# Moving four of a mixer's sixteen modulation steps ahead of its retention

## The chip, the cores and the metric

The kernel runs on one core of a Trainium2 chip. The metric is the device time of one execution in microseconds (us), taken as the median of several runs. Five engines work side by side and meet through semaphores: TensorE (PE in the rows; its weight loads are PEld), VectorE (DVE), ScalarE (ACT), GpSimd (POOL) and SyncE (SP), which here only issues loads.

## The reference, cut to what matters

Two models run one after the other on 256 tokens of width 1024. The first has two layers of feed-forward, mixer, feed-forward. The mixer is what the change touches:

```
proj = h @ w_in                       # rq rk rv rg | fq fk fv ff | gate_r gate_f
ret  = retention_chunkwise(rope(rq), rope(rk), rv)      # 4 heads of 128
y_ret = (silu(rg) * norm(ret) * ret_norm) @ w_o_ret
fox  = forgetting_attention(fq, fk, fv, log_f)          # 8 heads of 64, causal softmax
y_fox = fox @ w_o_fox
out  = (sigmoid(gate_r) * y_ret + sigmoid(gate_f) * y_fox) @ w_out
```

The second model needs, long before it starts, a modulation that depends on none of this:

```
mod = silu(c) @ w_ada_2[l] + b_ada_2[l]      # l = 0, 1; w_ada_2[l] is 1024 x 6144
```

It is taken in groups `(l, g)` of 2048 columns. A group is 8 weight parts of 128 x 2048 fp32, 1 MB each. Each of the two mixers carries two groups, so 16 parts; the other two groups lie elsewhere and are not touched.

## The kernel before, in words

Each engine has its own instruction stream, written out by hand in the order in which it runs, with waits between the streams. `pe_mix`, `act_mix`, `dve_mix` and `sp_mix` are one mixer on PE, ACT, DVE and SP.

**Weights.** All big weights go through one ring of four 1 MB buffers, `RAW` (`NRAW = 4`), in the order in which PE plans their use. SP issues the load of a part as soon as the part four places earlier has left its buffer. A part of `w_in` leaves it when ACT and DVE have split it into a high and a low half (`HI` on line 313, `LO` on lines 327 and 329), about two parts ahead of PE. A modulation part is read by PE straight from the ring (line 845), so it leaves when PE has used it. `load_chunks` (line 354) is the issue.

**The modulation as filler.** `pe_ada` is a generator: each `next(fill)` does one part, called a step here, W0 to W15: four matmuls of 32 x 512 into bank 5 that wait for that part's load. `dve_ada` and `act_ada` are its counterparts and are advanced at matching places. After a group's eighth step DVE adds the bias (line 883). ACT then stores the result (line 870) and issues the next group's bias load (line 861), where there is one. The first step of the second group, W8, must find bank 5 empty, so it waits for that addition.

**The mixer's order on PE.** Projections rq, rk, rv, fv, ff, fq, fk, rg, each two parts of `w_in` and 48 matmuls of 128 x 512 over two token tiles; the transposes of fq stand between fk and rg, those of fk (line 432) behind rg. Then the retention loop, `h` = 0 to 4 (lines 994 to 1007), with one step in each `h`: W0 to W4. Then the attention's loop, `i` = 0 to 10: scores of the pair of heads `i` (lines 1037 to 1044), then `fills(i)` steps (two at `i` = 0 and 1, otherwise one), then the transposes of pair `i - 1` (line 1056), then its predecessor's product with the values (line 1068). W5 to W15 lie at `i` = 0 to 8. Around them DVE takes each pair's maxima (line 1356), ACT the exponentials (line 1189); the transposed pairs are copied to one buffer, by ACT (line 1196) and DVE (line 1363) in turn. From `i` = 7 on (`SPLIT_FROM`) ACT and DVE put one split of the next projection's weights ahead of that work in each `i`. Then the gate projections gr and gf and the output projections follow.

Of the kernel before, what the change touches and what calls it, by code (L numbers as in the profile page):

```python
# [127 lines left out]
def build(nc, A, out, consts, decay, known):  # L128

    with ExitStack() as ctx:  # L130
# [233 lines left out]
        def pe_bank(q, name, rot):  # L364
            b = bank[name] = rot.take()
            return b
# [27 lines left out]
        def pe_proj(e, q, name, w, c0, ncol, xh, xl, tiles, banks, gain=None):  # L394
            if ncol > 256:
                pe_gemm(e, q, name, w, 0, 4, c0, ncol, xh[:, 0:4, :], xl[:, 0:4, :], tiles, banks, True, False, gain)
                pe_gemm(e, q, name, w, 4, 4, c0, ncol, xh[:, 4:8, :], xl[:, 4:8, :], tiles, banks, False, True, gain)
            else:
                pe_gemm(e, q, name, w, 0, 8, c0, ncol, xh, xl, tiles, banks, True, True, gain)
# [27 lines left out]
        def pe_turn(e, q, name, srcs, rot):  # L427

            b = pe_bank(q, name, rot)
            pe_free(q, b)  # L430
            for k, s in enumerate(srcs):
                x = e.matmul(PS[b][:, k * P:k * P + P], s, ident, start=True, stop=True, is_transpose=True)  # L432
            x.then_inc(*pe.up(name))
            return b
# [8 lines left out]
        def blocks(src, n=4, at=0):  # L443
            return [src[:, (at + k) * P:(at + k + 1) * P] for k in range(n)]
# [389 lines left out]
        def pe_ada(e, q, s, groups):  # L834
            for l, g in groups:
                b = 5
                for k in range(8):
                    for m in plan(f"ada {l}{g}{k}", ("w_ada_2", l), k, 1, 2048 * g, 2048, None, whole=True):
                        n = parts[m][0]
                        q.wait_ge(raw_in[n % NRAW].handle, 16 * (n // NRAW + 1))  # L840
                        q.wait_ge(*dve.at("c silu"))
                        if k == 0:
                            pe_free(q, b)
                        for j in range(4):
                            x = e.matmul(PS[b][32 * j:32 * j + 32, :], CS[:, k, :], RAW[:, n % NRAW, 512 * j:512 * j + 512],
                                         start=k == 0, stop=k == 7)
                        x.then_inc(*pe.up(f"used {m}"))
                    yield
                pe.also(f"ada {l}{g}")
                freed[b] = [(dve, f"mod {l}{g}")]  # L850
# [41 lines left out]

        SPLIT_FROM = {"mix0": 7, "mix1": 7, "qa": 30, "qb": 0}

        def fills(i):
            return 2 if i < 2 else 1

# [21 lines left out]
        def pe_mix(e, q, l):  # L919
            s, w, gain = f"mix{l}", ("w_in", l), 2 + l  # L920
            rot = rots[s]
            fill = pe_ada(e, q, s, M_FILL[l])
# [6 lines left out]
            def project(name, ncol=512):  # L929
                bb = [pe_bank(q, f"{s} {name} {t}", rot) for t in range(2)]  # L930
                if name == "rq":
                    pe_by_tile(e, q, f"{s} rq", w, OFF[name], XTh, XTl, [0, 1], bb,
                               lambda t: q.wait_ge(*dve.at(f"{s} xT {t}1 lo")), gain, second)
                else:
                    pe_proj(e, q, f"{s} {name}", w, OFF[name], ncol, XTh, XTl, [0, 1], bb, gain)
                for t in range(2):
                    freed[bb[t]] = [(dve, f"{s} {name} out {t}")] if name in ("rq", "rk") else \
                        [(act, f"{s} {name} out {t}")]
# [22 lines left out]
            def turn(name):  # L961
                for t in range(2):
                    if name in ("rq", "rk"):
                        q.wait_ge(*pool.at(f"{s} {name} rope {t}"))
                    else:
                        q.wait_ge(*act.at(f"{s} {name} out {t}"))
                    b = pe_turn(e, q, f"{s} {name}T {t}", blocks(m_tok[t]), rot)
                    freed[b] = [(act, f"{s} {name}T {t} in")]
# [9 lines left out]
            turn_narrow()  # L978
            project("fk")
            turn("fq")  # L980
            project("rg")
            turn("fk")
            rot = Banks([4, 0, 1, 2, 3])

# [40 lines left out]
            for i in range(11):  # L1025
                pair = (2 * i, 2 * i + 1)
                if i < 8:
# [3 lines left out]
                    for u in pair:  # L1031
                        h = u % 8
# [5 lines left out]
                    for u in pair:  # L1038
                        h, B = u % 8, PS[bank[f"{s} qk {u}"]]
# [7 lines left out]
                for _ in range(fills(i)):  # L1047
                    next(fill, None)
# [11 lines left out]
                if 0 <= i - 2 < 8:  # L1060
                    for u in (2 * i - 4, 2 * i - 3):
                        t, h = u // 8, u % 8
# [51 lines left out]
        def act_mix(e, q, l):  # L1114
            s = f"mix{l}"
            fill = act_ada(e, q, s, M_FILL[l], m_stage, lambda t: [act.at(f"{s} sq {t}")])
# [47 lines left out]
            for t in range(2):  # L1164
                e1, e2 = m_lf[:, 24 * t + 8:24 * t + 16], m_lf[:, 24 * t + 16:24 * t + 24]
                q.wait_ge(*dve.at(f"{s} ff one {t}"))
                e.activation(e2, e1, ACT.Ln).then_inc(*act.up(f"{s} ff ln {t}"))
            for h in range(5):
                next(fill, None)

            def ret_keep(t):
# [60 lines left out]
        def dve_mix(e, q, l):  # L1232
            s = f"mix{l}"
            fill = dve_ada(e, q, s, M_FILL[l], m_stage)
# [55 lines left out]
            def decay_spread(t):  # L1290
                z, _, e2 = (m_lf[:, 24 * t + 8 * i:24 * t + 8 * i + 8] for i in range(3))
                q.wait_ge(*dve.at(f"{s} ff min {t}"))
                q.wait_ge(*act.at(f"{s} ff ln {t}"))
                e.tensor_tensor(z, z, e2, ALU.subtract).then_inc(*dve.up())
                q.wait_ge(*dve.last())

                if t == 0:
                    e.tensor_copy(lfB[:, 0, :, :], z.unsqueeze(2).to_broadcast([P, 8, P])).then_inc(*dve.up())
                e.tensor_tensor((lfM, lfB[:, 1, :, :])[t], z.unsqueeze(2).to_broadcast([P, 8, P]),
                                C["below"].unsqueeze(1).to_broadcast([P, 8, P]), ALU.add).then_inc(*dve.up(f"{s} lfB {t}"))  # L1300
            for h in range(5):
                if h < 4:
                    p, b = m_p[h % 3], bank[f"{s} ret {h}"]
                    q.wait_ge(*pe.at(f"{s} ret {h}"))
                    if h == 3:
                        q.wait_ge(*pe.at(f"{s} ret out 0"))
                    e.tensor_tensor(p[:, 0:256], PS[b][:, 0:256], dec[:, h, :, :].rearrange("p b c -> p (b c)"),
                                    ALU.mult).then_inc(*dve.up())
                    e.tensor_tensor(p[:, 256:384], PS[b][:, 256:384], dec[:, h, 0, :], ALU.mult).then_inc(
                        *dve.up(f"{s} decayed {h}"))  # L1310

                if h == 0:
                    decay_one(0)
                    decay_one(1)
                if h in (1, 2):
                    decay_spread(h - 1)
                next(fill, None)
# [30 lines left out]
            for i in range(11):  # L1348
                for _ in range(fills(i)):
                    next(fill, None)  # L1350
# [2271 lines left out]
```

## Time and profile before

| what | us |
|---|---|
| median of 3 runs (lowest, highest) | 2440.7 (2438.46, 2447.58) |
| the profiled execution | 2435.61 |
| its span, first to last instruction | 2433.8 |
| mixer 0, from its last projection's end to the end of its attention loop | about 284 to 336 |
| mixer 1, the same | about 892 to 943 |

Times in rows count from the span's start. In a timeline row stand start, duration, engine, line, operation, out<-in and count; brackets hold idle time before it and what ended that. A DMA row's engine is the queue that issues it.

### The profile page before, as it was taken

The numbers are of one execution on the slowest core, as the hardware profiler recorded it, in microseconds if no ns is written. First come the engines' busy times: TensorE is split into PE (matmuls) and PEld (weight loads), VectorE is DVE, ScalarE is ACT, GpSimd is POOL, SyncE is SP. The second block draws the span as 40 slices with busy tenths as digits, with TensorE's granted clock in tenths as the row PEclk, the third lists the DMA queues.
The fourth block names the chain that finished last, engine by engine and source line by source line (L and its number), as shares of the span: only waits on it lengthen the run. The fifth ranks groups of instructions, "written<-read, shape, count | busy, mean of one in ns | idle before, by whom it ended". The sixth has DMA issues, their size and how long they took to land. (4 is left out here: it accounts for less than half of the span.)

```text
span 2433.8 us, 29399 instructions
## 1 busy us (share of the span) xinstructions
PE 2293.8 (94%) x11510; PEld 1821.5 (75%) x11510; DVE 1640.3 (67%) x2432; ACT 1324.6 (54%) x2024; POOL 243.6 (10%) x214
## 2 busy tenths in 40 slices
PE   8999999999999999999999988999988997999996
PEld 7888777788888876878876675787766855788782
DVE  5557456655655745665564777898997467899995
ACT  6555444655555545455534723777763352687870
POOL 0001000000000100000003710111114000111110
PEclk9999999999999999999999998999999998999998
DMA  7766675576676667558641037999993344799995
GB/s 276 259 224 193 221 280 173 176 256 218 214 259 225 196 222 275 173 185 312 232 143 38 1 139 282 374 374 362 354 339 121 123 139 156 279 361 355 349 370 201
DMA packets 177123, 573.78 MB, mean 236 GB/s; under 512 B 20037, under 2 KB 28677, under 8 KB 145232
## 3 DMA queue, kind: packets, MB, share of 16 engines
q1 hardware_dynamic: 152544, 501.93, 58.5%
q10 hardware_dynamic: 13776, 51.58, 5.4%
q0 software_dynamic: 10656, 18.29, 2.1%
q8 instruction: 95, 1.56, 0.3%
q14 instruction: 52, 0.43, 0.1%
HBM read 538.69 MB, written 53.58 MB: 243 GB/s over the span
## 5 line engine op out<-in xcount | busy, mean ns | idle before, releaser
L327 DVE TENSOR_TENSOR LO<-RAW,HI 128x1024 fp32r<-128x1024 f32 x558 | 658.8, 1221 | 204.1 <-ACT HI L313 202.6
L313 ACT ACTIVATE HI<-RAW 128x1024 fp32r<-128x1024 f32 x558 | 569.7, 1055 | 368.6 <-PE PS L387 192.1
L385 PE MATMUL PS<-HI,FR 128*128 128x512 f32 (+1 forms) x1776 | 689.1, 388 | 22.1 <-DVE FR L462 7.3
L387 PE MATMUL PS<-HI,FR 128*128 128x512 f32 (+1 forms) x1776 | 680.9, 383 | 0.0
L386 PE MATMUL PS<-LO,FR 128*128 128x512 f32 (+1 forms) x1776 | 680.4, 383 | 0.0
L313 ACT ACTIVATE HI<-RAW,SM 128x512 fp32r<-128x512 f32 (+2 forms) x576 | 360.2, 681 | 258.9 <-PE PS L387 157.0
L329 DVE SCALAR_TENSOR_TENSOR LO<-RAW,SM,HI 128x512 fp32r<-128x512 f32 (+2 forms) x576 | 378.9, 709 | 169.2 <-ACT HI L313 168.6
L385 PEld LDWEIGHTS PS<-HI,FR 128*128 128x128 f32 x1776 | 335.7, 189 | 95.2 <-DVE LO L327 12.9
L387 PEld LDWEIGHTS PS<-HI,FR 128*128 128x128 f32 x1776 | 335.3, 189 | 66.2
L386 PEld LDWEIGHTS PS<-LO,FR 128*128 128x128 f32 x1776 | 335.7, 189 | 62.2
L458 ACT ACTIVATE FR<-PS 128x512 fp32r<-128x512 f32 x224 | 122.5, 586 | 207.3 <-PE PS L432 195.7
L462 DVE TENSOR_TENSOR FR<-PS,FR 128x512 fp32r<-128x512 f32 x224 | 144.0, 675 | 132.5 <-ACT FR L458 132.4
L432 PEld LDWEIGHTS PS<-CN,SC 128*128 128x128 f32 x904 | 111.7, 164 | 52.1 <-DVE SC L3430 11.7
L432 PE MATMUL PS<-CN,SC 128*128 128x128 f32 x904 | 128.3, 278 | 22.6 <-DVE SC L3430 6.4
L415 PE MATMUL PS<-HI,FR 128*128 128x512 f32 x336 | 135.7, 404 | 12.7 <-DVE FR L462 9.4
L416 PE MATMUL PS<-LO,FR 128*128 128x512 f32 x336 | 132.9, 395 | 0.0
L417 PE MATMUL PS<-HI,FR 128*128 128x512 f32 x336 | 132.7, 395 | 0.0
L2538 PE MATMUL PS<-HI,FR 128*128 128x512 f32 x256 | 104.9, 410 | 9.7 <-DVE LO L327 9.7
L660 PE MATMUL PS<-HI,FR 128*128 128x512 f32 x288 | 112.1, 389 | 0.0
L658 PE MATMUL PS<-HI,FR 128*128 128x512 f32 x288 | 112.1, 389 | 0.0
L659 PE MATMUL PS<-LO,FR 128*128 128x512 f32 x288 | 112.1, 389 | 0.0
L2540 PE MATMUL PS<-HI,FR 128*128 128x512 f32 x256 | 100.2, 391 | 0.0
(381 smaller groups left out, 2422.3 us busy)
## 6 DMA issues: line engine op xcount, KB each, us to landing
RAW<-in_w_ffn_in SPq DMA_DIRECT2D x88, 1024.0 KB, 5.2
RAW<-in_w_gate SPq DMA_DIRECT2D x68, 1024.0 KB, 7.5
RAW<-in_w_up SPq DMA_DIRECT2D x68, 1024.0 KB, 7.2
RAW<-in_w_down SPq DMA_DIRECT2D x64, 1024.0 KB, 7.2
RAW<-in_w_ada SPq DMA_DIRECT2D x48, 1024.0 KB, 5.8
RAW<-in_w_ffn_out SPq DMA_DIRECT2D x44, 1024.0 KB, 5.0
RAW<-in_w_in SPq DMA_DIRECT2D x44, 1024.0 KB, 5.2
YD<-CN ACTq DMA_DIRECT2D x32, 1024.0 KB, 6.5
```

The lines of the kernel that those rows point to most:

```text
L313: e.activation(HI[:, i % NSPLIT, c], raw_of(j)[:, c], ACT.Copy, scale=1.0 if g is None else g).then_inc(*hi_done.up())
L327: e.tensor_tensor(LO[:, i % NSPLIT, c], raw_of(j)[:, c], hi, ALU.subtract).then_inc(*lo_done.up())
L329: e.scalar_tensor_tensor(LO[:, i % NSPLIT, c], raw_of(j)[:, c], g, hi, ALU.mult, ALU.subtract).then_inc(*lo_done.up())
L385: e.matmul(o, h, hi[:, j, :], start=first and k + j == 0, stop=False)
L386: e.matmul(o, h, lo[:, j, :], start=False, stop=False)
L387: x = e.matmul(o, ll, hi[:, j, :], start=False, stop=end)
L415: e.matmul(o, h, hi[:, j, :], start=r == 0, stop=False)
L416: e.matmul(o, h, lo[:, j, :], start=False, stop=False)
L417: x = e.matmul(o, ll, hi[:, j, :], start=False, stop=r == 7)
L432: x = e.matmul(PS[b][:, k * P:k * P + P], s, ident, start=True, stop=True, is_transpose=True)
L458: e.activation(dst, turned(name, m), ACT.Copy).then_inc(*act.up(f"{name} hi"))
L462: e.tensor_tensor(dst, turned(name, m), hi.bitcast(F32), ALU.subtract).then_inc(*dve.up(f"{name} lo"))
```

## The change

In both mixers the first four steps are taken out of the retention and attention loops: `LEAD = 4`. PE does W0 and W1 between the transposes of fq and the projection rg, W2 and W3 between rg and the transposes of fk. The loops are not changed otherwise, so the retention's five places now do W4 to W8, the attention's places W9 to W15, and those run out at `i` = 4. `act_mix` and `dve_mix` advance their generators by four as well, so the bias addition and the stores come earlier in their streams. The ring's order follows PE's: the parts W0 and W1 stand ahead of rg's two parts.

```diff
+        LEAD = 4
+
...
             project("fk")
             turn("fq")
+            for _ in range(LEAD // 2):
+                next(fill)
             project("rg")
+            for _ in range(LEAD // 2):
+                next(fill)
             turn("fk")
...
-            for h in range(5):
+            for h in range(LEAD + 5):
                 next(fill, None)
...
+            for _ in range(LEAD):
+                next(fill)
             for h in range(5):
                 if h < 4:
                     p, b = m_p[h % 3], bank[f"{s} ret {h}"]
```

The three places are `pe_mix`, `act_mix` and `dve_mix`, in this order. In the changed kernel the lines of the loops have numbers higher by 6 to 8.

PE, end of the projection rg and first heads of the retention in mixer 0, before (line 432 is the transposes of fk, line 845 a step, 994 and 995 the scores of a head):

```order
L387 MATMUL PS<-HI,FR 128x512
L432 MATMUL PS<-CN,SC 128x128 x8
L994 MATMUL PS<-SC 128x256
L995 MATMUL PS<-SC 128x128
L845 MATMUL PS<-RAW,CS 32x512 x4
```

The same place after:

```order
L387 MATMUL PS<-HI,FR 128x512
L845 MATMUL PS<-RAW,CS 32x512 x8
L432 MATMUL PS<-CN,SC 128x128 x8
L1000 MATMUL PS<-SC 128x256
L1001 MATMUL PS<-SC 128x128
L845 MATMUL PS<-RAW,CS 32x512 x4
```

Two steps (x8) now stand between rg's last matmul and the transposes; the step in the first head is W4 in place of W0.

PE, the attention's loop from `i` = 7 to its end, before (1037 to 1044 scores, 1056 transposes of a pair, 1068 products, 432 the transposes of the finished first tile):

```order
L1037 MATMUL PS<-SC 128x256 x2
L1043 MATMUL PS<-CN,SC 128x256
L1044 MATMUL PS<-CN,SC 128x128
L1043 MATMUL PS<-CN,SC 128x256
L1044 MATMUL PS<-CN,SC 128x128
L845 MATMUL PS<-RAW,CS 32x512 x4
L1056 MATMUL PS<-CN,SC 128x128 x4
L1068 MATMUL PS<-SC 128x64 x4
L432 MATMUL PS<-CN,SC 128x128 x4
L845 MATMUL PS<-RAW,CS 32x512 x4
L1056 MATMUL PS<-CN,SC 128x128 x4
L1068 MATMUL PS<-SC 128x64 x8
```

The same place after:

```order
L1043 MATMUL PS<-SC 128x256 x2
L1049 MATMUL PS<-CN,SC 128x256
L1050 MATMUL PS<-CN,SC 128x128
L1049 MATMUL PS<-CN,SC 128x256
L1050 MATMUL PS<-CN,SC 128x128
L1062 MATMUL PS<-CN,SC 128x128 x4
L1074 MATMUL PS<-SC 128x64 x4
L432 MATMUL PS<-CN,SC 128x128 x4
L1062 MATMUL PS<-CN,SC 128x128 x4
L1074 MATMUL PS<-SC 128x64 x8
```

The two steps at `i` = 7 and 8 are gone, as are those at `i` = 5 and 6.

ACT, from the bias load of the first group to the second pair's exponentials, before:

```order
L861 DMA HB<-in_b_ada 4x512 x2
L1189 ACT_TABLE_LOAD
L1189 ACTIVATE SC,SM<-PS,SM 128x128 x2
L1174 ACTIVATE SC<-PS 128x512
L870 DMA MOD<-HB 4x512 x2
L861 DMA HB<-in_b_ada 4x512 x2
L1189 ACTIVATE SC,SM<-PS,SM 128x128 x2
```

The same place after:

```order
L861 DMA HB<-in_b_ada 4x512 x2
L870 DMA MOD<-HB 4x512 x2
L861 DMA HB<-in_b_ada 4x512 x2
L1195 ACT_TABLE_LOAD
L1195 ACTIVATE SC,SM<-PS,SM 128x128 x2
L1180 ACTIVATE SC<-PS 128x512
L1195 ACTIVATE SC,SM<-PS,SM 128x128 x2
```

The first group's store and the second group's bias load moved from behind the first pair's exponentials to ahead of the table load for them.

## Rows read from the trace of the kernel before

**Rows 1.** Page: busy time, share of the span and instructions of each engine.

```profile
PE 2293.8 (94%) x11510; PEld 1821.5 (75%) x11510; DVE 1640.3 (67%) x2432; ACT 1324.6 (54%) x2024; POOL 243.6 (10%) x214
```

**Rows 2.** Windows: length, busy PE, PEld, DVE, ACT, POOL, clock, DMA share, GB/s.

```profile
261.50:272.70 11.20, 11.20 (x52) 9.23 (x52) 7.70 (x16) 5.92 (x9) 0.00 (x0) 1.00 0.53 187
272.70:285.30 12.60, 12.60 (x65) 10.65 (x64) 0.23 (x1) 3.57 (x7) 0.00 (x0) 1.00 0.25 83
296.40:304.80 8.40, 6.46 (x54) 2.58 (x50) 4.44 (x10) 1.82 (x6) 2.26 (x2) 1.00 1.01 395
```

**Rows 3.** Timeline of PE, mixer 0, retention and attention loops.

```profile
284.46 1.04 PE L432 MATMUL PS<-CN,SC 128*128 128x128 f32 x8
...
286.09 1.07 PE L845 MATMUL PS<-RAW,CS 128*32 128x512 f32 x8
287.08 0.70 PE L994 MATMUL PS<-SC 128*128 128x256 f32 x2
...
301.05 1.06 PE L845 MATMUL PS<-RAW,CS 128*32 128x512 f32 x8 [0.51 <-DMA RAW<-in_w_ada]
303.54 1.06 PE L845 MATMUL PS<-RAW,CS 128*32 128x512 f32 x8 [1.43 <-DMA RAW<-in_w_ada]
...
309.38 0.49 PE L1037 MATMUL PS<-SC 64*128 64x128 f32 x4 [1.09 <-ACT SC L1189]
...
323.15 1.06 PE L845 MATMUL PS<-RAW,CS 128*32 128x512 f32 x8
...
334.71 1.59 PE L1068 MATMUL PS<-SC 128*128 128x64 f32 x8 [1.64 <-DVE SC L1363]
```

**Rows 4.** Timeline of SP's queue, mixer 0; and the page's load times.

```profile
256.20 0.35 SPq L354 DMA_DIRECT2D RAW<-in_w_ada  x1
264.30 0.35 SPq L354 DMA_DIRECT2D RAW<-in_w_ada  x1
287.21 0.33 SPq L354 DMA_DIRECT2D RAW<-in_w_ada  x1
...
RAW<-in_w_in SPq DMA_DIRECT2D x44, 1024.0 KB, 5.2
```

**Rows 5.** Timeline of ACT, first group's store and the next bias load.

```profile
302.91 1.05 ACTq L870 DMA_DIRECT2D MOD<-HB  x2
304.00 1.08 ACTq L861 DMA_DIRECT2D HB<-in_b_ada  x2
```

**Rows 6.** Timelines of DVE and ACT, end of the attention's loop, mixer 0.

```profile
325.75 0.69 DVE L1363 COPY SC<-PS 128x512 f32<-128x512 f32 x1 [2.07 <-PE PS L1068]
...
328.61 0.74 DVE L1356 TENSOR_REDUCE SM<-PS 128x1 f32<-128x256 f32 x2
...
329.53 0.47 ACT L1189 ACTIVATE SC<-PS,SM 128x256 f32<-128x256 f32 x1
...
330.30 0.60 ACT L1196 ACTIVATE SC<-PS 128x512 f32<-128x512 f32 x1 [0.22 <-PE PS L1068]
...
332.64 1.41 DVE L329 SCALAR_TENSOR_TENSOR LO<-RAW,SM,HI 128x512 fp32r<-128x512 f32 x2 [0.53 <-ACT HI L313]
333.97 0.68 DVE L1363 COPY SC<-PS 128x512 f32<-128x512 f32 x1
```

**Rows 7.** Windows of PE behind the loop: length, busy, granted clock, DMA, GB/s.

```profile
335.00:336.00 1.00, 1.00 (x8) 0.58 1.05 410
336.00:337.00 1.00, 1.00 (x4) 0.50 1.05 406
338.00:339.00 1.00, 1.00 (x5) 0.72 0.81 295
```

**Rows 8.** Timeline of PE, the waits in mixer 1's attention loop.

```profile
910.59 1.07 PE L845 MATMUL PS<-RAW,CS 128*32 128x512 f32 x8 [1.40 <-DMA RAW<-in_w_ada]
...
916.15 0.49 PE L1037 MATMUL PS<-SC 64*128 64x128 f32 x4 [0.73 <-ACT SC L1189]
...
941.48 1.10 PE L1068 MATMUL PS<-SC 128*128 128x64 f32 x8 [1.64 <-DVE SC L1363]
```

## The prediction, made before the changed kernel ran

> **What bounds the kernel now.** I read the page's busy shares first: PE is busy in 94% of the span, no other engine in more than 75% [rows 1]. So work moved on PE costs its full time wherever PE has no gap, and is free only where it fills one. The next view is the windows around the moved steps. While fk and rg are projected, PE is busy in all 11.2 and all 12.6 us [rows 2]: no gap to fill there. DMA idles instead, with a share of 0.25 in the second window [rows 2]. At the front of the attention's loop it is the reverse: PE is busy in 6.46 of 8.40 us, and DMA runs at 395 GB/s with a share of 1.01 [rows 2]. The timeline names the gaps. Steps W7 and W8 wait 0.51 and 1.43 us for their weights, the fourth pair's scores wait 1.09 for ACT, and the last product waits 1.64 for a copy by DVE [rows 3]. That is all the waiting on PE that the timeline puts down to anyone between the last projection and the end of this loop, 4.7 us. In mixer 1 the same places show 1.40, 0.73 and 1.64, or 3.8 us [rows 8]. All waits in both loops come to 8.4 us, 0.35% of the time, so a gain that a measurement of this kernel can tell from no change (about 0.5%, 12.2 us) would need these waits and more.
>
> **What is moved.** A step takes PE from 286.09 to 287.08, 0.99 us [rows 3]. Per mixer, four steps enter the projections, where nothing hides them: the retention starts 4 × 0.99 = 3.96 us later. Four steps leave the attention's loop, at i = 5 to 8. The question is how much of 3.96 the loop gives back.
>
> **Does the insertion disturb the projections?** The ring now holds W0 and W1 ahead of rg's two parts, so these are loaded two places later, where before W0 and W1 were issued: at 256.20 and 264.30 [rows 4]. A w_in load lands 5.2 us after its issue [rows 4], so at 261.4 and 269.5. PE now wants rg at about 274.7 (the fk projection ends at 272.7 [rows 2], then two steps), its second half 5.5 us after that, so there are over 10 us for either split. I cost this at nothing; the cover is those 10 us, and if a load took that much longer, PE would wait the excess. W2 and W3 are issued when W0 and W1 are used, near 274.6, with 12 us to land. SP is moved past nothing else.
>
> **The front of the attention's loop.** The ring holds four parts. Before, W0 to W3 lie in it when the retention starts, and loading restarts with W4, issued at 287.21, 0.13 us after W0's use ended at 287.08 [rows 3, 4]. From there loads run back to back: W7 is read when it lands, at 301.05, W8 at 303.54, a pace of 2.49 us per part [rows 3]. After, W2 to W5 lie in the ring and loading restarts with W6, once W2 is used. W2 follows rg, whose end at 284.46 moves by two steps, so W2's use ends at 284.46 + 3 × 0.99 = 287.43, against 287.08: the restart comes 0.35 us later, although the retention starts 3.96 us later. So the fifth part after the restart, now W10, lands at 303.54 + 0.35 = 303.89, W11 at 306.38, W12 at 308.87. The loop's first two places read W9 to W12, so W12 ends at 308.87 + 0.99 = 309.86, where W8 ended at 304.53: **+5.33 us**, of which 3.96 is the moved work and 1.37 is added waiting. Without any wait for weights W12 would end at 304.53 - 0.51 - 1.43 + 3.96 = 306.55, or +2.02, and that is the lower bound of this term. Above, a pace 10% slower for the six parts from W6 adds 1.5.
>
> Two things ride along. ACT now stores the first group and issues the next bias load (1.05 + 1.08 us [rows 5]) before the table load for the exponentials. That delays the first pair's exponentials by about 2 us, but PE wants them only behind W12, so the wait for weights covers it; without that cover up to 2.1 us would show. DVE's bias addition comes behind the last retention scores, and W8 waits for it with bank 5, behind ACT's bias load, which has some 5 us to land. A late one would hold W8, but PE's wait for W12 is longer than that delay, unless it passes 2.5 us.
>
> **The middle.** From W8's end at 304.53 to the end of the seventh pair's scores at 323.15 is 18.62 us before [rows 3], with four steps in it. After, W13 to W15 are left: -0.99. The wait of 1.09 goes, since the fourth pair's scores now find ACT ahead; DVE's chain to the gated second tile starts later, and I put 0.4 us of new wait on it, between nothing and 1.09. So the scores end at 309.86 + 18.62 - 0.99 - 0.69 = 326.79, **+3.64** over before. In mixer 1 the wait is 0.73 [rows 8], so 0.33 goes and the lag is +4.00.
>
> **The tail.** Before, the last product starts at 334.71, 11.56 us after those scores [rows 3]. Three steps leave this stretch, 2.97 us, and PE alone would be ready 11.56 - 1.64 - 2.97 = 6.95 us after the scores. But the last wait is on a chain of ACT and DVE. It starts with the copy at 325.75, released by PE's product, which comes 0.99 earlier without the step at i = 6. From there DVE has its scaling, one split of weights and the maxima at 328.61 in a row; ACT's second exponential starts at 329.53; the copy at 330.30 waited 0.22 for PE, which goes; then a transposed half, a split on ACT, its low half on DVE at 332.64, and the copy at 333.97 that PE waits for [rows 6]. All of it stays, so the chain ends 0.99 + 0.22 = 1.21 earlier: 10.35 us after the scores, and PE waits 3.40 instead of 1.64. The lag at the last product is +3.64 - 1.21 = **+2.43** in mixer 0 and +4.00 - 1.21 = **+2.79** in mixer 1. Bounds: PE alone gives 3.40 less, nothing gained on the chain 1.21 more.
>
> **The clock.** Right behind this wait the granted clock is half, 1.2 GHz, for some 3 us: 0.58, 0.50, 0.50 (337 to 338 reads like 336 to 337) and 0.72 [rows 7]. The matmuls there lose 0.42 + 0.50 + 0.50 + 0.28 = 1.70 us. The wait gets longer, so I keep this fall, and its price, as it is. What follows is bound by PE, so the lag reaches the end.
>
> Of the Trainium skill, "TensorE: Matmul & The Clock Gate", section "HAM oscillation — how this bites in real kernels", speaks against the change: gaps between bursts of matmuls cost twice, once as a wait and again as half clock afterwards, so work that fills gaps should stay there. Here the one gap of 1.64 us is followed by such a fall, and those of 0.51 and 1.43 us are not [rows 3, 7], so the trace agrees in part; by that rule longer gaps in both places would add falls at 1.70 us each.
>
> **The sum.** +2.43 + 2.79 = +5.2 us. The profiled execution took 2435.61, so 2440.8 on that footing. It lies 5.1 below the median of the runs shown; on the median's footing the forecast is 2440.7 + 5.2 = 2445.9, rounded to **2446**.
>
> **Rivals.**
> (a) The weights come in time after all, since four more are loaded in DMA's idle stretch before the loops. Then the front is at its lower bound, 3.31 less per mixer: 5.2 - 6.6 = -1.4, so 2439. If the tail's chain yields as well, 3.40 less per mixer, it is -8.2, so 2432.5. For it: DMA's share of 0.25 around rg [rows 2]. Against: the ring holds no more than four parts, and the restart moves by only 0.35 us.
> (b) Slower. TensorE's clock falls at the front too, where PE's waits grow from 1.94 to 309.86 - 306.55 = 3.31 us, and stays down longer behind the tail. Each further fall costs 1.70. One further per mixer gives 2446 + 3.4 = 2449.5, two 2452.7; from there it is slower by over 0.5%. For it: the fall behind 1.64 us of waiting [rows 7]. Against: no fall behind W8's wait, with two steps of PE work between the waits there.
> (c) The moved steps are free where they go, because PE's busy time hides slack: -7.9 + 5.2 = -2.7, so 2438. Against: the full windows [rows 2].
>
> **How the numbers follow.** The forecast, with its bounds on front, middle and tail: 0.60, from 2441 to 2450. (a) 0.18, of which 0.05 for the lower figure. (b) 0.14, of which 0.06 over the bound. (c) 0.05. Something unnamed 0.03. The range leaves out the far ends of (a) and (b): 2437 to 2452. Faster by over 0.5% (under 2428.5) none of the cases reaches: 0.02. Slower by over 0.5% (over 2452.9): 0.06. Within: 0.92.
>
> **What would show it.** In the changed kernel's timeline: the retention starts some 4 us later with PE full up to there; rg's parts never wait; W10 to W12 wait for their loads, W12 some 5.3 us behind where W8 was, relative to the end of fq's transposes; the scores at i = 6 end 3.6 us behind; the last product waits over 3 us for DVE's copy; one fall of the clock per mixer. I am wrong if W12 does not wait for its load, if the copy before the last product is there early, or if PE waits for rg's weights.

## The result, and the profile after

| | before | after |
|---|---|---|
| median (lowest to highest, runs), us | 2442.28 (2436.94 to 2448.5, 10) | 2449.77 (2441.8 to 2452.95, 10) |
| ratio to before | | 1.0028, 95% interval 1.0016 to 1.0039 |
| the profiled execution, its span, us | 2435.61, 2433.8 | 2449.91, 2448.1 |

The changed kernel is slower by 4 to 9.5 us. That is inside the forecast range and inside 0.5%, but 3.8 us above the forecast of 2446. Of these 3.8 us, 1.6 are the reference: the three runs that the forecast stood on had a median of 2440.7, the ten here 2442.28. As a difference between the kernels, 5.2 us was forecast and 7.5 measured.

Times of different kernels are compared within a mixer. "Rel" is the time since that mixer's fq transposes began (272.67 and 880.33 before, 272.35 and 885.18 after). "The landmark behind the branches" is the first matmul on `w_out`, on line 385, which waits 1.41 us in every kernel here: everything a mixer loses up to there is in its rel. Mixer 0, first before, then after:

```profile
366.56 0.50 PE L385 MATMUL PS<-HI,FR 128*128 128x512 f32 x1 [1.41 <-DVE FR L462]
```

```profile
369.83 0.50 PE L385 MATMUL PS<-HI,FR 128*128 128x512 f32 x1 [1.41 <-DVE FR L462]
```

"i" is the place in the attention's loop, "the last product" the last of the products with the values.

The page's first line answers [rows 1]; the shares are unchanged:

```profile
PE 2303.9 (94%) x11510; PEld 1828.3 (75%) x11510; DVE 1641.7 (67%) x2432; ACT 1323.1 (54%) x2024; POOL 241.6 (10%) x214
```

The timeline of PE in mixer 0 answers [rows 3] (columns as there); the last two rows are mixer 1's and answer [rows 8]:

```profile
288.13 1.09 PE L432 MATMUL PS<-CN,SC 128*128 128x128 f32 x8
...
300.16 1.06 PE L845 MATMUL PS<-RAW,CS 128*32 128x512 f32 x8 [0.88 <-DVE HB L883]
...
305.55 1.06 PE L845 MATMUL PS<-RAW,CS 128*32 128x512 f32 x8 [0.34 <-DMA RAW<-in_w_ada]
308.30 1.94 PE L845 MATMUL PS<-RAW,CS 128*32 128x512 f32 x8 [1.68 <-DMA RAW<-in_w_ada]
...
326.79 0.60 PE L1062 MATMUL PS<-CN,SC 128*128 128x128 f32 x4
...
337.15 1.97 PE L1074 MATMUL PS<-SC 128*128 128x64 f32 x8 [2.65 <-DVE SC L1371]
...
921.28 1.06 PE L845 MATMUL PS<-RAW,CS 128*32 128x512 f32 x8 [2.25 <-DMA RAW<-in_w_ada]
...
950.20 1.97 PE L1074 MATMUL PS<-SC 128*128 128x64 f32 x8 [2.65 <-DVE SC L1371]
```

The transposes of fk, with which I count the start of the retention, begin at rel 15.78 (288.13), 3.99 later than before. W8 has a new wait of 0.88. W11 and W12 wait for their loads, the last product for DVE's copy: 2.65 where before had 1.64. Two durations are nearly doubled, W12's 1.94 and the last product's 1.97. The windows of PE say why (length, busy, granted clock, DMA share, GB/s). Here is the front of the loop, then the stretch behind it, mixer 0:

```profile
307.00:308.00 1.00, 0.00 (x0) 1.00 1.00 418
308.00:309.00 1.00, 0.70 (x4) 0.60 1.01 426
309.00:310.00 1.00, 1.00 (x8) 0.50 1.09 442
310.00:311.00 1.00, 1.00 (x8) 0.50 0.97 393
311.00:312.00 1.00, 1.00 (x8) 0.70 0.96 401
```

```profile
336.00:337.00 1.00, 0.00 (x0) 0.50 0.00 0
337.00:338.00 1.00, 0.84 (x4) 0.50 0.39 41
338.00:339.00 1.00, 1.00 (x7) 0.50 0.80 240
...
341.00:342.00 1.00, 1.00 (x3) 0.50 0.71 170
342.00:343.00 1.00, 1.00 (x5) 0.84 1.04 408
```

At the front the clock is at 1.2 GHz behind the wait for W12. Before, it was whole behind the wait for W8, of 1.43:

```profile
304.00:305.00 1.00, 1.00 (x12) 1.00 1.05 442
```

At the tail the clock falls within the longer wait, and the matmuls then run at half clock for five windows (339 to 341 read like 338), where before it was some 3 us. Busy share times the missing clock, summed over the windows, is 1.58 (front) + 2.58 us (tail) of matmul time in mixer 0, against 1.70 in [rows 7]. In mixer 1 the same sums are 1.70 + 3.26, against 1.71.

Where the time went, from landmarks:

| lag of after behind before, us | mixer 0 | mixer 1 |
|---|---|---|
| start of the retention | 3.99 | 3.99 |
| start of the last product (rel 64.80 and 65.02, before 62.04 and 61.15) | 2.76 | 3.87 |
| landmark behind the branches (97.48 and 98.32, before 93.89 and 93.01) | 3.59 | 5.31 |

The sum is 8.9 us. The two profiled executions lie 14.3 us apart; the other 5.4 arise where the change does nothing, for instance a clock fall of 1.71 us in the next feed-forward, behind a wait of 2.16 us that both kernels have. The ten times of the kernel before differ by 11.6 us among themselves, so from here on the landmarks carry the argument. They come from one execution of each kernel.

### The profile page after: what moved, and what is told of

It is laid out like the page before. It is cut to its first block and busy times, and to the rows that moved or that the text cites. A ratio compares the mean times of both kernels' runs of the same rounds, so it can differ in the third digit from the quotient of the medians.

```text
span 2448.1 us, 29401 instructions
## 1 busy us (share of the span) xinstructions
PE 2303.9 (94%) x11510; PEld 1828.3 (75%) x11510; DVE 1641.7 (67%) x2432; ACT 1323.1 (54%) x2024; POOL 241.6 (10%) x214
```

## Experiments

**1. Are the loads of the weights what holds the front?** Both kernels, with modulation parts that load half their columns and read them twice. The modulation's values are therefore others.

```diff
-                e.dma_start(raw, chunk_ap(n)).then_inc(*raw_in[n % NRAW].up(by=16))
+                src = chunk_ap(n)
+                if chunks[n][0][0] == "w_ada_2" and first_part(n) in light:
+                    raw, src = raw[:, :, 0:1024], src[:, :, 0:1024]
+                e.dma_start(raw, src).then_inc(*raw_in[n % NRAW].up(by=16))
...
+                        if s in SPLIT_FROM and s.startswith("mix"):
+                            light.add(m)
...
-                            ... RAW[:, n % NRAW, 512 * j:512 * j + 512],
+                            ... RAW[:, n % NRAW, 512 * (j % 2):512 * (j % 2) + 512] if m in light else
+                                RAW[:, n % NRAW, 512 * j:512 * j + 512],
```

> The changed kernel, but of every modulation part in the mixers only half of the columns is loaded (0.5 MB), and a step reads that half twice: the modulation is not the reference's, the work on PE is the same. Theory (the front of the attention's loop waits for loads): W9 to W12 no longer wait for a load, so W12 ends about 3 us earlier against the start of the retention (2.0 us of waits and 0.9 of half clock in mixer 0, 2.25 and 0.8 in mixer 1), the fall of the clock at the front goes, the wait of over 2.5 us before the last product stays. About 6 us less in all. Rival (ACT, delayed by the earlier store and bias load, holds the front): W11 and W12 still start late and the front gives under 1 us.

> The kernel before with the same half loads (the modulation is not the reference's). Theory: the waits of W7 and W8 go (1.94 us in mixer 0, 1.40 in mixer 1), part of it comes back as a longer wait of the fourth pair's scores for ACT. Against it the changed kernel with half loads should still lag by 1 to 2 us per mixer at the last product, since the moved steps are paid ahead of the retention and the tail does not give them back. Rival (loads were the whole cost): with half loads both kernels reach the last product at the same time, within 0.5 us.

PE in the changed kernel with half loads, mixer 0 (lines are 7 higher):

```profile
309.39 1.07 PE L851 MATMUL PS<-RAW,CS 128*32 128x512 f32 x8 [0.51 <-DMA RAW<-in_w_ada]
312.81 0.49 PE L1050 MATMUL PS<-SC 64*128 64x128 f32 x4 [1.15 <-ACT SC L1202]
335.71 1.10 PE L1081 MATMUL PS<-SC 128*128 128x64 f32 x8 [2.65 <-DVE SC L1378]
```

W12 ends 3.17 us earlier in mixer 0 and the clock stays up at the front in both mixers. But the fourth pair's scores now wait 1.15 for ACT, and the last product comes at rel 62.97 and 62.96. That is no more than 0.4 to 0.8 ahead of the same order with full loads and no fall at the front (experiment 2: 63.79, 63.36). In the kernel before, half loads took the waits of W7 and W8 away and put others in their place, and in mixer 1 the last product stayed at rel 61.15 to the hundredth:

```profile
304.35 1.06 PE L851 MATMUL PS<-RAW,CS 128*32 128x512 f32 x8 [0.91 <-DVE HB L890]
310.69 0.49 PE L1044 MATMUL PS<-SC 64*128 64x128 f32 x4 [1.65 <-ACT SC L1196]
337.22 1.10 PE L1075 MATMUL PS<-SC 128*128 128x64 f32 x8 [1.64 <-DVE SC L1370]
```

In mixer 0 of that run the last product came later than before, at rel 62.65 against 62.04: the clock fell at the front, behind the wait of 1.65 for ACT.

```profile
312.00:313.00 1.00, 1.00 (x6) 0.50 0.03 12
```

So at the front two chains run side by side, loads and ACT with DVE, and the waits for one cover the other. The loads are worth less than a microsecond of the way to the last product there, and a fall can follow the wait for either chain. Nor are they the whole cost of the change: in mixer 1, where neither half-load kernel falls at the front, the changed one still lags by 1.81 at the last product (62.96 against 61.15). (The totals of 2430.81 and 2416.53 us are no measure: with another modulation the second model does other work, 11410 matmul instructions in all in place of 11510.)

**2. Are the moved steps paid in full?** The changed kernel, W1 to W3 with one of their four matmuls, and then with all four but 64 of 512 columns. Both leave out part of the modulation.

```diff
-                        for j in range(4):
+                        for j in (range(1) if s.startswith("mix") and (l, g) == groups[0] and 0 < k < LEAD else range(4)):
```

```diff
+                        w = 64 if s.startswith("mix") and (l, g) == groups[0] and 0 < k < LEAD else 512
...
-                            x = e.matmul(PS[b][32 * j:32 * j + 32, :], CS[:, k, :], RAW[:, n % NRAW, 512 * j:512 * j + 512],
+                            x = e.matmul(PS[b][32 * j:32 * j + 32, 0:w], CS[:, k, :], RAW[:, n % NRAW, 512 * j:512 * j + w],
```

> The changed kernel, but W1, W2 and W3 of each mixer do one of their four matmuls (three quarters of three steps left out, 2.2 us of PE per mixer; the modulation is not the reference's). Theory (the steps are paid in full ahead of the retention, and the front behind it is held by loads that restart when W2 has been used): the retention starts 2.2 us earlier, W12 ends only 1.5 us earlier, because W1 and W2 alone bring the restart forward. Rival (the steps are free where they go): the retention starts at the same time. Rival (PE alone sets the front): W12 ends 2.2 us earlier as well.

> The changed kernel, but W1, W2 and W3 of each mixer take 64 of each 512 columns (seven eighths of three steps left out; the modulation is not the reference's). The light steps before cost as much as whole ones, so a step's price seems to be that of its columns, with its four matmuls side by side. Theory (a step is paid in full ahead of the retention): the retention starts 2.2 to 2.6 us earlier against the transposes of fq; the last product gains less, 1.5 to 2, since loads restart only 1.5 to 1.7 earlier. Rival (the steps are free where they go): the retention starts at the same time again.

The first edit is a miss that taught something. W2 and W3 with one matmul each take as long as with four, and the retention starts where it did. PE, first the one-matmul kernel, then the kernel with narrow steps:

```profile
289.40 1.90 PE L845 MATMUL PS<-RAW,CS 128*32 128x512 f32 x4
291.24 1.09 PE L432 MATMUL PS<-CN,SC 128*128 128x128 f32 x8
```

```profile
272.74 1.03 PE L432 MATMUL PS<-CN,SC 128*128 128x128 f32 x8
286.27 1.09 PE L432 MATMUL PS<-CN,SC 128*128 128x128 f32 x8
```

With narrow columns the retention starts at rel 13.53 (286.27 - 272.74), 2.25 earlier, and in mixer 0 the last product at 61.85, 1.94 earlier than the 63.79 of the one-matmul run. So in this mixer a microsecond ahead of the retention, with the loads restarting earlier too, is nearly a microsecond at the end. In mixer 1 this run shows the fall at the front, 3.09 us of matmul time, and its last product comes at 64.77.

The one-matmul run has the changed kernel's timing up to W12, and waits for the weights like it, but without a fall at the front. PE, the start of W12 and the last product in mixer 0:

```profile
311.66 1.07 PE L845 MATMUL PS<-RAW,CS 128*32 128x512 f32 x8 [1.42 <-DMA RAW<-in_w_ada]
...
339.29 1.10 PE L1074 MATMUL PS<-SC 128*128 128x64 f32 x8 [2.65 <-DVE SC L1371]
```

It therefore prices that fall: last product at 63.79 and 63.36 against 64.80 and 65.02, so **1.01 and 1.66 us**. The price is good to some 0.5 us: three later runs with the same order up to there and no fall at the front (splits behind, filler, tail order) end the scores at i = 6 between rel 52.91 and 53.71, the one-matmul run at 53.41 and 53.00, the changed kernel at 54.44 and 54.66. (The single times, 2445.47 and 2444.36 us, say little beside the landmarks.)

**3. What is the last product waiting for?** First, the splits of the next weights earlier (two parts each at i = 5 and 6); then behind the other work of their i, in both kernels.

```diff
-                if i >= SPLIT_FROM[s]:
-                    hi_parts(e, q, of["ada %d%d7" % M_FILL[l][-1]][0], 1)
+                if i in (5, 6):
+                    hi_parts(e, q, of["ada %d%d7" % M_FILL[l][-1]][0], 2)
```

> The changed kernel with the next projection's four splits at i = 5 and 6, two in each, in place of one in each i from 7 to 10 (the changed order loads these weights early enough for it). Theory (the last product waits for a chain of ACT and DVE that holds two splits): the wait of 2.65 us falls under 1 us, the half clock behind it goes or shrinks, together 3 to 4.5 us per mixer: 6 to 9 us under the changed kernel, level with the kernel before or up to 2 us faster. Rival (the chain is held by maxima, exponentials and copies alone, or the splits only move the wait to i = 6 and 7): under 2 us in all.

```diff
-                if i >= SPLIT_FROM[s]:
-                    hi_parts(e, q, of["ada %d%d7" % M_FILL[l][-1]][0], 1)
...
                 if i == 7:
                     turn_hi("fT", FT[0], 0)
+                if i >= SPLIT_FROM[s]:
+                    hi_parts(e, q, of["ada %d%d7" % M_FILL[l][-1]][0], 1)
```

DVE's `lo_parts` moves in the same way in each; `SPLIT_FROM[s]` is 7.

> The changed kernel with the splits of i = 7 to 10 behind the other work of their i on ACT and DVE, not ahead of it. Theory (the chain to the last product is long because two splits stand in it): second exponential of the last pair 1.3 us earlier, copy directly behind the transposes; the wait of 2.65 falls to under 1.2 us, the half clock behind it shrinks or goes: 2.5 to 4 us per mixer, 5 to 8 us under the changed kernel. Rival (the splits are only as far from the critical chain as before, PE waits for them in the next projection): the last product comes earlier, but the projection behind it waits for its weights, and under 2 us remain.

> The kernel before with the splits of i = 7 to 10 behind the other work of their i. Theory: its wait of 1.64 falls under 0.8 us and the half clock behind it goes in one or both mixers: 2 to 5 us under the kernel before, a version that beats both. Rival: the projection behind waits instead, within 1 us of the kernel before.

Early splits: 2453.54 us, ratio to before 1.0046 (1.0029 to 1.0064), a miss. The wait only moves up the chain, and grows:

```profile
332.15 1.14 PE L1062 MATMUL PS<-CN,SC 128*128 128x128 f32 x4 [4.00 <-ACT SC L1195]
343.01 1.10 PE L1074 MATMUL PS<-SC 128*128 128x64 f32 x8 [0.85 <-DVE SC L1371]
```

Splits behind: 2444.09 us in the changed kernel, ratio to before 1.0004 (0.9987 to 1.0022), 2444.52 and 1.0003 (0.9987 to 1.0019) in the kernel before. The tail's waits stay at 2.65 and 1.64, against what I expected. The changed kernel's total fell by 5.7 us all the same, as I had expected. In the profiled execution neither mixer has the fall at the front, and the last product comes at rel 63.31 and 63.04. So a total near the kernel before does not tell which wait has gone. DVE in the changed kernel shows what my edit left in place:

```profile
332.95 0.69 DVE L462 TENSOR_TENSOR FR<-PS,FR 128x512 fp32r<-128x512 f32 x1 [2.03 <-ACT FR L458]
334.17 1.41 DVE L329 SCALAR_TENSOR_TENSOR LO<-RAW,SM,HI 128x512 fp32r<-128x512 f32 x2 [0.53 <-ACT HI L313]
335.50 0.68 DVE L1369 COPY SC<-PS 128x512 f32<-128x512 f32 x1
```

The split at the end of i = 7 still precedes the last pair's copy, which stands in i = 8; so does the first tile's low half, which waits for ACT.

So the next edit moves both behind that copy: no split before the end of i = 8, on ACT and on DVE, so three splits in the loop instead of four, and the low half at i = 8. DVE's part of it:

```diff
-                if i >= SPLIT_FROM[s]:
-                    lo_parts(e, q, of["ada %d%d7" % M_FILL[l][-1]][0], 1)
...
-                if i == 7:
+                if i == 8:
                     dve_lo(e, q, f"{s} fT 0", tile(FT[1], 0), tile(FT[0], 0))
+                if i >= 8:
+                    lo_parts(e, q, of["ada %d%d7" % M_FILL[l][-1]][0], 1)
```

> The changed kernel in which nothing of the next projection's weights is split, and the turned first attention tile gets its low half, only after the last pair's weights have been copied (splits of i = 7 leave; those of i = 8, 9, 10 stand at the end of their i; the low half of the first tile moves from i = 7 to i = 8). My theory (the 2.65 us wait at the last product is the chain on VectorE: low half 333.87 to 334.50, split 335.09 to 336.42, and only then the copy, although its transposes end at 333.35): the copy comes at about 333.4 of the old scale, the last product at about 334.1, 3.0 earlier (rel 61.8 instead of 64.80), its wait falls under 1 us, the clock stays whole behind it, the projection's landmark comes 3 to 4.5 earlier per mixer, so 2440 to 2445 against 2449.8 of after. Rival (ScalarE's part of the splits is what is late; taken from ahead of the product the wait comes back at the projection, for its first split weights): a wait of 2 us or more at the first matmul of the gate's projection, with the clock fall, and no gain at that landmark.

> The kernel before with the same edit. My theory: its tail wait of 1.64 us falls under 0.8 and its clock fall goes too, so 1 to 3 us earlier per mixer at the projection's landmark, 2436 to 2440 where before has 2442. The gain is smaller than in the changed kernel, since there the longer tail is part of what the change costs. Rival (first split weights late): the wait stands at the projection instead, and the time stays within 0.1% of before.

The changed kernel gets **2440.99 us, ratio to before 0.9992** (0.998 to 1.0005): by the total it is no longer slower than the kernel before. DVE, then PE:

```profile
333.19 0.69 DVE L1369 COPY SC<-PS 128x512 f32<-128x512 f32 x1 [2.77 <-PE PS L1074]
333.80 0.68 DVE L462 TENSOR_TENSOR FR<-PS,FR 128x512 fp32r<-128x512 f32 x1
334.39 2.73 DVE L329 SCALAR_TENSOR_TENSOR LO<-RAW,SM,HI 128x512 fp32r<-128x512 f32 x4
```

```profile
333.94 1.10 PE L1074 MATMUL PS<-SC 128*128 128x64 f32 x8 [0.85 <-DVE SC L1369]
335.85 0.50 PE L385 MATMUL PS<-HI,FR 128*128 128x512 f32 x1 [0.81 <-DVE LO L329]
```

The copy is released by PE and by nothing else. The last product comes at rel 61.57 and 61.16, 2.2 us ahead of the one-matmul run in both mixers; neither run has a fall at the front. Part of the wait goes on to the gate's projection, 0.81 for its first split weights, and against what I expected the clock still falls there, in mixer 0 for 1.7 us of matmul time, in mixer 1 for 3.0:

```profile
947.00:948.00 1.00, 1.00 (x3) 0.50 0.30 37
```

The landmark behind the branches comes at 94.48 and 95.23, 3.0 and 3.1 earlier than in the changed kernel. Part of that is the fall at the front, which this execution lacks: against the one-matmul run (95.65 and 95.23), which lacks it too, 1.2 us is left in mixer 0 and nothing in mixer 1. It is still 0.6 and 2.2 behind the kernel before. In the kernel before the same edit brings nothing: 2442.04 us, 0.9998 (0.9982 to 1.0013). Its last product is 1.24 and 0.78 earlier (rel 60.80 and 60.37), but the projection then waits twice, 0.81 and, for its next split, 1.50, so that nothing is left although the clock stays up:

```profile
341.45 0.50 PE L385 MATMUL PS<-HI,FR 128*128 128x512 f32 x1 [1.50 <-DVE LO L329]
```

Thus the order of ACT's and DVE's work at the tail is what holds the changed kernel's last product. What a better order gains there, the wait for the gate's split weights and the clock behind it take back in great part.

**4. What do the clock falls behind the tail cost?** The changed kernel with 11 matmuls of 128x128 on constants into bank 5, which the modulation has left, ahead of the last product.

```diff
+                if i == 9:
+                    pe_spin(e, q, 11, Banks([5]))
                 if 0 <= i - 2 < 8:
                     for u in (2 * i - 4, 2 * i - 3):
```

> The changed kernel with eleven matmuls of 128 x 128 into an unused bank ahead of the last product, 2.4 us of PE work without use where PE waits 2.65. Theory (the half clock behind the last product comes from that wait): the last product starts at the same time, within 0.3 us, no fall of the clock at the tail, the projections behind come 1.7 to 2.5 us earlier per mixer. Rival (the fall comes from the thin work of the whole loop): the clock falls just the same.

PE, and one of its windows behind the tail:

```profile
335.30 2.67 PE L441 MATMUL PS<-CN 128*128 128x128 f32 x22
338.12 1.10 PE L1076 MATMUL PS<-SC 128*128 128x64 f32 x8
```

```profile
340.00:341.00 1.00, 1.00 (x6) 1.00 1.06 410
```

The filler takes the place of the wait; the last product comes at rel 63.29 and 63.92, against 63.79 and 63.36 in the one-matmul run. The clock falls nowhere in either loop. From the last product to the landmark behind the branches it takes 30.24 us (93.53 - 63.29) in mixer 0 and 30.26 in mixer 1, where the one-matmul run, with its fall of 1.71, takes 31.86, before 31.85, and after, with falls of 2.58 and 3.26, 32.68 and 33.30. The differences are what these falls cost in time: 1.6, 2.4 and 3.1 us. The single time, 2444.58 us, says little beside the landmarks.

**5. The rest, taken away together.** The tail order of experiment 3; three filler matmuls ahead of the last product and three ahead of the gate's projection; one step for each i from i = 1 on, so that the loads keep up; and the first bias load one step earlier.

```diff
-            return 2 if i < 2 else 1
+            return 2 if i < 1 else 1
...
             parts_of("fk")
+            next(fill)
             turn_in("fq")
...
```

> The changed kernel with the three losses that its trace shows taken away together: ScalarE issues the first bias load one step earlier (ahead of fq's turned copies); the modulation's steps in the attention's loop go two at i = 0 and one at i = 1 to 6 (instead of two at i = 0 and 1 and one to i = 5); the tail order of e9, with three 128x128 matmuls into the modulation's idle bank ahead of the last product and three ahead of the gate's projection (0.73 us by e8's row, 2.67 us for 11, against waits of 0.85 and 0.81). My theory, by landmarks of each mixer against e9 (last product at 61.57 and 61.16, the landmark behind the branches at 94.48 and 95.23): the wait of 0.88 for the bias addition goes; the front's waits for loads (0.55, 0.38, 1.40 and 0.20, 1.94) fall below 0.7 in sum, and what is left there is a wait for ScalarE's first exponentials of up to 1.3; the last product comes 1.5 to 2.5 earlier, at 58.7 to 60.1; no clock fall behind it, so the landmark comes at 90 to 92.5, ahead of the kernel before (93.89, 93.01) by 1 to 3. That is 2436 to 2440 where before has 2442, a ratio of 0.9975 to 0.999. Rival (the front's waits were cover for ScalarE's and VectorE's chain): a wait of 2 us or more for an exponential at i = 1 to 4 or at i = 7, the last product not before 61, and the time that of e9 within 0.1%.

2440.91 us, 1.0002 (0.999 to 1.0014): by the total no better than the tail order alone. The last product comes at rel 61.31 and 62.51, so nothing is gained at the front; in mixer 1 the clock falls behind the wait for ACT there. Behind the fillers it does not fall, and the landmark behind the branches comes at 92.60 and 93.78, 1.9 and 1.5 ahead of the tail order alone. Two waits stand out on PE, and one row on DVE:

```profile
300.39 1.07 PE L845 MATMUL PS<-RAW,CS 128*32 128x512 f32 x8 [0.88 <-DVE HB L883]
...
312.66 0.49 PE L1043 MATMUL PS<-SC 64*128 64x128 f32 x4 [1.55 <-ACT SC L1197]
```

```profile
299.56 0.69 DVE L883 TENSOR_TENSOR HB<-PS,HB 128x512 f32<-128x512 f32 x1 [1.74 <-PE PS L1013]
```

The bias load was issued at 270.07, and W8 still waits 0.88. The row names line 1013, a product of the retention. The kernel notes "first group done" as TensorE's count at the moment the generator runs again, one step later; by then the retention's last product has been counted too. The last run notes it at W7 itself. It also computes one exponential of a single number behind the logarithms, which brings the table load of 1.28 us to where ACT idles.

```diff
                         x.then_inc(*pe.up(f"used {m}"))
+                    if k == 7:
+                        pe.also(f"ada {l}{g}")
+                        freed[b] = [(dve, f"mod {l}{g}")]
                     yield
-                pe.also(f"ada {l}{g}")
-                freed[b] = [(dve, f"mod {l}{g}")]
...
+            e.activation(stat[0:1, 510:511], rs[0][0:1, :], ACT.Exp)
             for h in range(LEAD + 4):
                 next(fill, None)
```

> The kernel of e11 with two edits more. (1) The end of the modulation's first group is noted at its own last matmul (W7) and not one step later: as the kernel stands, VectorE's bias addition waits for TensorE's count after the last retention product. (2) ScalarE computes one exponential of one number right after the two logarithms, so that the exponential's table (1.28 us) is loaded in its idle time there and not ahead of the first pair's exponentials. My theory on the wait of 0.88 ahead of W8, which e11 left where it was although its bias load was issued some 20 us earlier: it comes from that count, not from the bias load as my prediction had it; with (1) the addition comes at about rel 26.2 and W8's wait falls under 0.25. Rival on it (the addition waits for something else, such as the stage or VectorE itself): 0.88 stays. My theory on the wait of 1.55 for ScalarE at the fourth pair (rel 40.07): it ends the chain from the first exponentials, which stood behind the table load; with (2) it falls to 0.8 or less, the fall of the clock behind it in mixer 1 goes, and the last product comes at 59 to 60.5 (e11: read at 61.3 in mixer 0). Rival on it (VectorE's gate of the retention, 307.92 to 312.6 without a break, ends that chain and starts with GpSimd's root): the wait stays within 0.3 of 1.55. By landmarks the branches then end at 90 to 92 against 93.89 and 93.01 of before, 2 to 3 us a kernel-half, so a ratio of 0.9975 to 0.9995; by the rivals 0.9995 to 1.001.

**2436.7 us (2430.36 to 2442.52, 12 runs), ratio to before 0.9978 (0.9964 to 0.9992)**: faster than the kernel before by 0.1 to 0.4%, and than the changed one. DVE, PE and ACT:

```profile
299.02 0.69 DVE L884 TENSOR_TENSOR HB<-PS,HB 128x512 f32<-128x512 f32 x1 [0.91 <-PE PS L845]
```

```profile
299.86 1.06 PE L845 MATMUL PS<-RAW,CS 128*32 128x512 f32 x8
...
332.18 1.11 PE L1077 MATMUL PS<-SC 128*128 128x64 f32 x8
```

```profile
293.70 1.28 ACT L1179 ACT_TABLE_LOAD   x1
...
302.13 0.37 ACT L1199 ACTIVATE SC<-PS,SM 128x128 f32<-128x128 f32 x1 [6.93 <-DVE SM L1368]
```

W8 starts at rel 26.97 instead of 27.81, without a wait that is named. The fourth pair waits for no exponential, the clock falls nowhere in either loop, the last product comes at rel 59.29 and 59.66, and the landmark behind the branches at 90.56 and 90.93, 3.3 and 2.1 ahead of the kernel before. W8's wait is the work of the first edit, since DVE's row now names the step itself. Whether the earlier table load or the earlier W8 took away the fourth pair's wait, this run does not separate. Nor was it tried whether the kernel before would gain as much from the same repairs, so that the moved steps themselves gain anything is not shown.

## Why the prediction came out as it did

**The moved steps are paid where they go.** Right: 3.96 forecast, 3.99 measured in both mixers, PE full up to there, no wait for rg's weights. Rival (c) is out.

**The front.** W12, forecast 5.33 behind where W8 stood, started 5.08 behind (308.30 + 0.32 against 303.54; the 0.32 is the difference of the two fq starts), and its own matmuls at half clock added 0.87 (1.94 instead of 1.07). In the one-matmul run, without the fall, it starts 5.29 and 5.47 behind. The ring's restart and its pace were right; rival (a) is out as well. Right too was that the wait for weights covers ACT's delay: with half loads the fourth pair's scores wait 1.15 for ACT.

**The middle.** I let the loop give back too little here. From W12's start to the scores at i = 6 the one-matmul run makes up 2.36 us of its lag in mixer 0 and 2.07 in mixer 1, where I had 1.69 and 1.33. The 0.4 us of new wait that I put there did not come: no wait of PE shows between W12 and the last product. The other 0.3 us stays open. Without a fall at the front the order of the changed kernel therefore lags by 1.75 and 2.21 at the last product (63.79 and 63.36), where I had 2.43 and 2.79.

**The tail.** The chain from the scores at i = 6 to the last product was forecast at 10.35 us and took 10.36 (337.15 - 326.79), and the same in mixer 1; that the splits and the low half stand in it is shown by the tail order of experiment 3. PE's wait was forecast at 3.40 and came to 2.65, because PE itself needed 7.71 us and not 6.95.

**The clock.** This is the step that failed: "so I keep this fall, and its price, as it is". A further fall came at the front of each mixer, at 1.01 and 1.66 us, and the fall behind the tail grew by 0.83 and 1.44 us on the way to the landmark. With the lag of 3.96 (1.75 + 2.21) this gives 3.96 + 2.67 + 2.27 = 8.90, the sum of the table. So in the profiled execution the likeliest case was not what happened. Rival (b) was, between its one and its two further falls per mixer, in both places that it named. That its 2449.5 is so near the measured 2449.8 is luck in part: it stood on a reference of 2440.7 where the measured one stands on 2442.28 (and its own terms, 2446 + 3.4, make 2449.4), and a front like this one has a fall in some executions only. How often it comes in the ten timed ones, no run shows. My argument against it, that none followed W8's wait of 1.43, took one execution for a rule. At the tail a gap cost twice in all but the filled cases and one kernel; at the front it did so in three mixers of twelve (counted in the last section). So the rule weighed there, of the Trainium skill's "TensorE: Matmul & The Clock Gate", section "HAM oscillation — how this bites in real kernels", is borne out in part.

**W8 and the bias.** The wait was named as possible and came; its cause was named wrongly. It was not the bias load but the count that the bias addition waits for. Experiment 5 shows both: an earlier bias load left the wait at 0.88, the earlier count took it away.

## What to carry to other kernels

Work that fills gaps is not worth its own duration when it is moved away: ask first which chain sets the end of that loop once the filler has left, and put nothing that can wait into that chain. Price a longer wait on TensorE with the clock fall that may follow, at each place where it grows. When a wait survives the removal of its supposed cause, look at what event the waiting instruction really counts. And when a total comes out as hoped, look whether the wait that you meant to remove has gone.

## What the runs showed of the hardware

The same wait brings a clock fall in one execution and none in another. Six kernels with full loads have the changed kernel's order up to the front (itself, one-matmul, early splits, splits behind, filler, tail order), which makes twelve mixers. Their longest single waits for the weights are 1.3 to 2.3 us; a fall followed in three mixers, both of the changed kernel and one with early splits, and none in nine. A wait of 2.25 us was followed by a fall (mixer 1 of the changed kernel), one of 2.29 was not (mixer 1 with the splits behind). At the tail a wait of 2.65 us cost between 1.7 and 3.4 us of matmul time, one of 1.64 us 1.7 in all six mixers that have it. With the gaps filled by matmuls on constants no fall came there in three kernels, six mixers; nor did one in the kernel before with the tail order, at unfilled waits of 0.85, 0.81 and 1.50 us.

Four matmuls with 32 columns of weights each, into the four quarters of a bank, take as long as one: 1.90 us for two steps of one matmul each, 1.92 for two steps of four (mixer 0 of the changed kernel). The Trainium skill's "TensorEngine Tiling (Array Packing)", section "Key Properties", says that such tiles work independently of each other; the rows agree.
